# Expert rows through device memory, weights in 8 KB pieces, and six low parts on GpSimd, in a hybrid encoder step

## The chip, the cores and the metric

One of the eight cores of a Trainium2 chip runs the whole program. The metric is device time in microseconds, the median of three runs. A core has five engines with instruction streams of their own: TensorE (PE, matrix products), VectorE (DVE), ScalarE (ACT), GpSimd (POOL) and SyncE (SP, which only issues DMAs here). They wait for one another through semaphores. The work lies in SBUF (128 partitions) and in the eight PSUM banks P0 to P7, into which TensorE writes.

## The reference

One step of a two-layer encoder on 288 tokens (256 of a prompt, 32 of running streams), width 1024, all in float32. Layer 0 is a pooling mixer and a dense SwiGLU block of 2816 hidden columns; then keys and values are projected once; layer 1 is forgetting attention over them and a mixture of experts. The part that matters here is the last:

```python
def moe_swiglu(x, w_router, w_gu, w_down):
    logits = (x @ w_router).astype(jnp.float32)
    top_v, top_i = lax.top_k(logits, TOP_K)          # 2 of 8 experts for each token
    top_w = jax.nn.softmax(top_v, axis=-1)
    gates = jnp.sum(jax.nn.one_hot(top_i, N_EXPERTS) * top_w[..., None], axis=-2)
    out = jnp.zeros(x.shape, jnp.float32)
    for e in range(N_EXPERTS):
        out = out + gates[..., e:e + 1] * swiglu(x, w_gu[e], w_down[e])
    return out
```

`swiglu` is `(silu(x @ gate) * (x @ up)) @ down`. An expert's weights are 3 x 1024 x 2816 floats, 34.6 MB; the eight experts' 276.8 MB are most of what the kernel reads.

## The kernel before

Float32 products are made from three products of a faster format, float32r. Each operand is split into a high part (a copy into that format, made by ScalarE) and a low part (operand minus high part, a subtraction), and TensorE adds high x high, high x low and low x high (`three`, `products`, L540 is the one line where all products are recorded).

The order of the program is: norms and pooling, the dense block (22 column blocks, some 60 to 265 us), projections of queries, keys and values, attention of prompt and of streams, output projection, routing, then the experts. From about 557 us on, the experts run one after another in a loop (`Fori`) on every engine. An expert takes up to CAP = 128 tokens; if one had more, a second and third pass of the loop would run (they don't here).

An expert's work is cut into eleven units of 256 hidden columns (`BLK`). A unit is 24 gate-and-up products (512 columns wide, the row block `xh`, `xl` stationary, eight chunks of the width 1024), one activation on ScalarE (L1246), a multiplication on VectorE (L1676), two transposes (L938) with a split of the hidden block into `hTh` (ScalarE, L1232) and `hTl` (VectorE, L1659), and 12 down products, made one unit later. The weights come by SyncE in three DMAs of 1 MB a unit (gate, up, down; the first two in runs of 1 KB, the last in runs of 4 KB) into four ring places of 24 KB per partition. A split takes 2048 floats per partition, so a unit has three: the high part by ScalarE into `w_hi` (L1227), the low part by VectorE into `w_lo` (L1654). There are three buffers of each; which product must have ended before a buffer is written again is counted in semaphores (`e_ga`, `e_gb`, `e_dn`). The two first splits of each expert are made by GpSimd, high part (L510) and low part (L512), while the expert before ends; for the first expert they are made during the output projection.

Tokens reach an expert by one-hot products. VectorE builds two masks from each token's rank within the expert (`make`, L1703 and L1706: `Dx` scaled by the token's inverse norm, `Dg` by its gate). TensorE gathers the rows with 24 products of `htok` and `Dx` (`gather`), ScalarE and VectorE split them into `xh` (L1204) and `xl` (L1643). After the last unit, ScalarE copies the expert's output to `ytok` (L1255), TensorE turns it back to tokens with six products of `DgT` and `ytok`, and VectorE adds them into `acc` (L1689). Between two experts this chain stands on TensorE, in the order `turn`, `gather` of half the width, the last `down`, `gather` of the other half, six scatter products.

After the loop VectorE drains, and GpSimd stores `acc` (L530, L532). Earlier on GpSimd's queue: constants, small loads, low parts of the projections' weights (`p_low`, L461, first needed at the end of the dense block), stores of keys and values.

## Time and profile before

| | |
|---|---|
| three runs | 1421.46, 1423.52, 1423.75 us (median 1423.52) |
| span of the profiled execution, first to last instruction | 1421.5 us |
| its own time, beside the runs | equal to the lowest of them, 1421.46 us |
| busy, share of the span | PE 93%, DVE 73%, ACT 54%, POOL 17% |
| bytes moved by DMA | 339.25 MB, mean 239 GB/s |
| expert stage, first to last weight product | 557.24 to 1400.3 us |

Times in the profile are microseconds from the first instruction, unless marked ns. A matrix product's duration is modelled and overlaps the next one's, so the pace of products is read from their starts. PEld is the loading of stationary operands, which runs beside the products. An arrow in brackets names the engine that ended a wait.

### The profile page before, as it was taken

How to read it: one execution, taken by the hardware profiler on the slowest of the kernel's cores; microseconds unless marked ns; L12 is line 12 of the kernel's file. 1: busy time of each engine (PE TensorE's matmuls, PEld its weight loads, DVE VectorE, ACT ScalarE, POOL GpSimd, SP SyncE). 2: the span in 40 equal slices, each digit the busy share in tenths (PEclk: the TensorE clock that was granted, in tenths of full speed). 3: DMA queues.
4: the chain of work that ended last, by engine and by line, in shares of the span. 5: the costliest groups of instructions: out<-in, count | busy, mean ns of one | idle time of the engine just before them, and what ended most of it. 6: DMA issues, size and time to landing. Idle time of an engine off the chain costs nothing.

```text
span 1421.5 us, 19311 instructions
## 1 busy us (share of the span) xinstructions
PE 1324.2 (93%) x7035; PEld 1116.3 (79%) x7035; DVE 1036.3 (73%) x1216; ACT 768.0 (54%) x875; POOL 237.2 (17%) x108
## 2 busy tenths in 40 slices
PE   3899999788999897999999999999999999999996
PEld 2799999777987676887887887887887887887884
DVE  6744356599657435897897887887886897897884
ACT  3433345443432113774774774774774774774772
POOL 6000000424400040005005005005005005005000
PEclk8999999898999897999999999999999999999998
DMA  9545643313300172989989989989989989989981
GB/s 246 163 152 164 244 141 119 119 60 119 120 34 1 51 255 84 340 296 341 341 297 336 344 297 333 347 296 331 352 295 327 337 298 339 338 298 338 343 277 36
DMA packets 250948, 339.25 MB, mean 239 GB/s; under 512 B 8482, under 2 KB 212274, under 8 KB 250895
## 3 DMA queue, kind: packets, MB, share of 16 engines
q1 hardware_dynamic: 246318, 334.71, 69.4%
q0 software_dynamic: 1456, 3.83, 0.8%
q8 instruction: 33, 0.54, 0.2%
q10 hardware_dynamic: 3120, 0.01, 0.2%
q14 instruction: 21, 0.16, 0.0%
HBM read 334.84 MB, written 3.68 MB: 238 GB/s over the span
## 4 chain that ended last, share of the span: by engine, by line
PE 85%; DVE 10%; ACT 2%; issue 2%; DMA 0%; POOL 0%; DVEq 0%; SPq 0%; ACTq 0%; POOLq 0%
PE P L540 82%; DVE w_lo L1654 2%; PE P L938 1%; DVE rstd L1417 1%; ACT w_hi L1227 1%; DVE QS L1426 1%; DVE regE L1424 1%; PE P L755 1%; DMA regD<-in_state_pool 0%; DVE ring L1403 0%; PE P L558 0%; DVE regC L1431 0%; DVE rstd L1301 0%; DVE regB L1316 0%; DVE regE L1307 0%
## 5 line engine op out<-in xcount | busy, mean ns | idle before, releaser
L1654 DVE TENSOR_TENSOR w_lo<-ring,w_hi 128x2048 fp32r<-128x2048 f32 x248 | 587.1, 2367 | 90.3 <-ACT w_hi L1227 78.7
L1227 ACT ACTIVATE w_hi<-ring 128x2048 fp32r<-128x2048 f32 x248 | 474.5, 1913 | 69.3 <-PE P L540 69.3
L540 PE MATMUL P<-w_hi,xh 128*128 128x512 f32 x704 | 283.4, 403 | 2.6 <-DVE xl L1643 2.6
L540 PE MATMUL P<-w_hi,xl 128*128 128x512 f32 x704 | 276.0, 392 | 0.0
L540 PE MATMUL P<-w_lo,xh 128*128 128x512 f32 x704 | 275.7, 392 | 0.0
L540 PE MATMUL P<-uh,w_hi 128*128 128x288 f32 x656 | 199.7, 304 | 11.1 <-issue 3.9
L540 PE MATMUL P<-uh,w_lo 128*128 128x288 f32 x656 | 195.4, 298 | 0.0
L540 PE MATMUL P<-ul,w_hi 128*128 128x288 f32 x592 | 176.8, 299 | 0.0
L510 POOL TENSOR_TENSOR w_hi<-ring,ones 128x2048 fp32r<-128x2048 f32 x16 | 57.8, 3611 | 650.3 <-DMA ring<-in_w_moe_down 650.3
L540 PEld LDWEIGHTS P<-w_hi,xh 128*128 128x128 f32 x704 | 132.6, 188 | 33.3 <-issue 8.6
L540 PEld LDWEIGHTS P<-w_hi,xl 128*128 128x128 f32 x704 | 132.6, 188 | 28.1
L540 PEld LDWEIGHTS P<-w_lo,xh 128*128 128x128 f32 x704 | 133.0, 189 | 25.0
L540 PE MATMUL P<-w_hi,hTh 128*128 128x512 f32 x352 | 138.4, 393 | 13.7 <-DVE hTl L1659 13.7
L540 PE MATMUL P<-w_hi,hTl 128*128 128x512 f32 x352 | 137.9, 392 | 0.0
L540 PE MATMUL P<-w_lo,hTh 128*128 128x512 f32 x352 | 137.6, 391 | 0.0
L540 PEld LDWEIGHTS P<-uh,w_hi 128*128 128x128 f32 x656 | 125.0, 191 | 14.6 <-issue 9.3
L540 PEld LDWEIGHTS P<-uh,w_lo 128*128 128x128 f32 x656 | 125.9, 192 | 0.0
L540 PEld LDWEIGHTS P<-ul,w_hi 128*128 128x128 f32 x592 | 113.3, 191 | 0.2
L461 POOL TENSOR_TENSOR w_lo<-ring,w_hi 128x2048 fp32r<-128x2048 f32 x12 | 55.8, 4648 | 259.1 <-ACT w_hi L1080 259.1
L540 PEld LDWEIGHTS P<-w_hi,hTh 128*128 128x128 f32 x352 | 66.4, 189 | 28.5 <-DVE w_lo L1654 15.0
L512 POOL TENSOR_TENSOR w_lo<-ring,w_hi 128x2048 fp32r<-128x2048 f32 x16 | 86.7, 5417 | 1.3
L1232 ACT ACTIVATE hTh<-P 128x256 fp32r<-128x256 f32 x88 | 33.8, 384 | 85.0 <-PE P L938 85.0
(282 smaller groups left out, 1679.6 us busy)
## 6 DMA issues: line engine op xcount, KB each, us to landing
ring<-in_w_moe_gu SPq DMA_DIRECT2D x176, 1024.0 KB, 7.9
ring<-in_w_moe_down SPq DMA_DIRECT2D x88, 1024.0 KB, 11.4
ring<-in_w_ffn_gu SPq DMA_DIRECT2D x22, 1024.0 KB, 8.0
ring<-in_w_ffn_down SPq DMA_DIRECT2D x4, 2816.0 KB, 10.1
ring<-in_w_kvf SPq DMA_DIRECT2D x4, 2048.0 KB, 8.2
ring<-in_w_q SPq DMA_DIRECT2D x2, 2048.0 KB, 9.1
ring<-in_w_o SPq DMA_DIRECT2D x2, 2048.0 KB, 7.8
ring<-in_cache_k SPq DMA_DIRECT2D x1, 2048.0 KB, 8.0
```

What stands on the lines that cost most here:

```text
L461: pool.tensor_tensor(p_part(w_lo, g), p_raw(g), p_part(w_hi, g).bitcast(F32), ALU.subtract)\
L510: pool.tensor_tensor(w_hi[:, buf(q, 0), :], w, ones[:, 0:1].to_broadcast([128, 2048]), ALU.mult).then_inc(S("first_hi"), 1)
L512: pool.tensor_tensor(w_lo[:, buf(q, 0), :], w, w_hi[:, buf(q, 0), :].bitcast(F32), ALU.subtract)\
L540: return pe.matmul(out, lhsT, rhs, start=start, stop=stop, **kw)
L755: m = pe.transpose(P[3 + n % 2][:, 128 * t:128 * t + 128], Pp[:, n % 3, 128 * t:128 * t + 128], ident[:, :])
L938: m = pe.transpose(P[2][:, 128 * f:128 * f + 128], hm[:, uu % 2, 128 * f:128 * f + 128], ident[:, :])
L1227: act.activation(w_hi[:, buf(q, uu), :], ring[:, s, w:w + 2048], ACT.Copy).then_inc(S("w_hi"), 1)
L1232: act.activation(hTh[:, uu % 2].rearrange("p f n -> p (f n)"), P[2][:, 0:256], ACT.Copy)\
L1417: dve.reciprocal(rstd[:, i % 2, :], rms[:, i % 2, :]).then_inc(S("head_rstd"), 1)
L1424: dve.scalar_tensor_tensor(qz[ps, 2 * c + a, :], r[ps, :], gq8[ps, :], rstd[ps, i % 2, :], ALU.mult, ALU.mult).then_inc(S("q_a"), 1)
L1426: m = dve.scalar_tensor_tensor(QS[ps, c, q4:q4 + NS], r[ps, NP:TOK], gq8[ps, :], rstd[ps, i % 2, NP:TOK], ALU.mult, ALU.mult)
L1654: dve.tensor_tensor(w_lo[:, buf(q, uu), :], ring[:, s, w:w + 2048], w_hi[:, buf(q, uu), :].bitcast(F32), ALU.subtract)\
```

## The change

Rows no longer go through one-hot products. VectorE works out for each token and each of its two experts a row number (`dest_i`); ScalarE scales the rows (`urows`); GpSimd writes them with six indirect DMAs into a table in device memory (`x_rows`, filled with zeros by 48 DMAs from GpSimd early in the dense block, together with the second and third passes' part of `y_rows`). For each expert GpSimd loads a block of 128 rows, and TensorE transposes it (`x_turn`, eight transposes) in the middle of the expert before. An expert's output is copied out by ScalarE, which also issues the store to `y_rows`; after the last expert GpSimd gathers two rows for each token with six indirect DMAs, VectorE combines them with the gates, and SyncE stores the result in three parts.

The weights come in 33 pieces of 2048 floats per partition (8 KB) an expert, into eleven places over the same ring, in the order of use. The units are one of 256 hidden columns and five of 512, with gate and up as separate pieces, so that runs are 2 KB long (1 KB in the first unit). A piece is twelve products of 512 columns, or 24 of 256. Pieces 5, 11, 16, 22, 27 and 32 have their low parts made by GpSimd in a buffer pair of their own (`b_hi`, `b_lo`); the other 27 go through the three buffers of `w_hi` and `w_lo`, the high part three pieces ahead. GpSimd makes no high parts any more, and the first splits of an expert are no longer made by it. The dense block, the projections and attention are untouched, but for a VectorE wait for the fills ahead of the head norms and for the first expert's pieces, which are loaded as places come free during attention.

```diff
+RING = 11
+ROWS = PASSES * CAP
+UNITS = [(0, 256)] + [(256 + 512 * i, 512) for i in range(5)]
+
+
+def expert_pieces():
+
+
+    out = []
+    for u, (_, n) in enumerate(UNITS):
+        parts = n // 256
+        out += [("gate", u, q) for q in range(parts)] + [("up", u, q) for q in range(parts)]
+        if u:
+            out += [("down", u - 1, q) for q in range(UNITS[u - 1][1] // 256)]
+    return out + [("down", len(UNITS) - 1, q) for q in range(2)]
...
+PIECES = expert_pieces()
+NPIECE = len(PIECES)
+POOL_PIECES = (5, 11, 16, 22, 27, 32)
+BPIECES = len(POOL_PIECES)
+APIECES = NPIECE - BPIECES
+A_PIECES = [n for n in range(NPIECE) if n not in POOL_PIECES]
+A_OF = {n: a for a, n in enumerate(A_PIECES)}
+B_OF = {n: b for b, n in enumerate(POOL_PIECES)}
...
+        def piece_used(eng, it, n):
+
+            if n in B_OF:
+                eng.wait_ge(S("b_used"), it * BPIECES + (B_OF[n] + 1 + B_USED))
+            else:
+                eng.wait_ge(S("a_used"), it * APIECES + (A_OF[n] + 1 + A_USED))
+
+        def high_part(n):
+            return b_hi[:, :] if n in B_OF else w_hi[:, A_OF[n] % 3, :]
+
+        def low_part(n):
+            return b_lo[:, :] if n in B_OF else w_lo[:, A_OF[n] % 3, :]
...
+            def load_piece(e, n):
+
+                kind, u, q = PIECES[n]
+                base, width = UNITS[u]
+                if kind == "down":
+                    w = ins["w_moe_down"][0, bass.ds(e, 1)].rearrange("e (k p) n -> p (e k) n", p=128)
+                    at = base // 128 + 2 * q
+                    src, dst = w[:, at:at + 2, :], piece(n).rearrange("p (c n) -> p c n", c=2)
+                else:
+                    w = ins["w_moe_gu"][0, bass.ds(e, 1)].rearrange("e (k p) n -> p (e k) n", p=128)
+                    ks, at = 2048 // width, base + (FF if kind == "up" else 0)
+                    src = w[:, ks * q:ks * q + ks, at:at + width]
+                    dst = piece(n).rearrange("p (k n) -> p k n", k=ks)
+                sp.dma_start(dst, src).then_inc(S(landed(n)[0]), 16)
...
+                for n in range(NPIECE):
+                    before = n - RING
+                    if before >= 0:
+                        piece_split(sp, it, before)
                     else:
-
-                        v = earlier_user(uu)
-                        sp.wait_ge(S("w_lo"), it * SPLITS + (E_LO + split_no(2, v % BLK) - (SPLITS if v < 0 else 0)))
-                        if v == 0:
-                            sp.wait_ge(S("first_lo"), it * 2 + 2)
-                    s = EXP_SLOT[uu]
-                    wgu = ins["w_moe_gu"][0, bass.ds(e, 1)].rearrange("e (k p) n -> p (e k) n", p=128)
-                    wdn = ins["w_moe_down"][0, bass.ds(e, 1)].rearrange("e (k p) n -> p (e k) n", p=128)
-                    sp.dma_start(exp_gu[s][:, :, 0], wgu[:, :, 256 * uu:256 * uu + 256]).then_inc(S(f"arrived{s}"), 16)
-                    sp.dma_start(exp_gu[s][:, :, 1], wgu[:, :, FF + 256 * uu:FF + 256 * uu + 256])\
-                      .then_inc(S(f"arrived{s}"), 16)
-                    sp.dma_start(exp_dn[s], wdn[:, 2 * uu:2 * uu + 2, :]).then_inc(S(f"arrived{s}"), 16)
-
-            load_expert(0, 0)
+                        piece_split(sp, it - 1, before + NPIECE)
+                    load_piece(e, n)
...
+            zero_rows = QS[:, :, :].rearrange("p c n -> p (c n)")
+            for p in range(PASSES):
+                for e in range(NE + 2):
+                    pool.dma_start(x_rows[e, p], zero_rows).then_inc(S("filled"), 16)
+                for e in range(NE + 1 if p else 0):
+                    pool.dma_start(y_rows[e, p], zero_rows).then_inc(S("filled"), 16)
...
+            xflat = x_rows.rearrange("e s p n -> (e s p) n")
+            yflat = y_rows.rearrange("e s p n -> (e s p) n")
             for t in range(3):
-                pool.tensor_copy(acc[:, t, :], htok[:, t, :]).then_inc(S("acc_init"), 1)
-            with pool.Fori(1, NE) as e:
-                expert(e)
-            pool.wait_ge(S("most_ready"), 1)
+                r = 128 if t < 2 else NS
+                for i in range(2):
+                    pool.indirect_dma_start(xflat, bass.IndirectOffsetOnAxis(ap=dest_i[0:r, i, t:t + 1], axis=0),
+                                            urows[0:r, t, :], None).then_inc(S("scattered"), 16)
+            pool.wait_ge(S("scattered"), 96)
...
+            def expert(e, it, p):
+
+                pool.wait_ge(S("e_x"), it * 2 + 2 * (p + 1))
+                load_rows(e + 1, p)
+                for b, n in enumerate(POOL_PIECES):
+                    pool.wait_ge(S("b_hi"), it * BPIECES + (b + 1))
+                    pool.tensor_tensor(b_lo[:, :], piece(n), b_hi[:, :].bitcast(F32), ALU.subtract).then_inc(S("b_lo"), 1)
...
+            pool.wait_ge(S("routed"), LOWS)
+            for t in range(3):
+                r = 128 if t < 2 else NS
+                for i in range(2):
+                    pool.indirect_dma_start(yg[0:r, t, i, :], None, yflat,
+                                            bass.IndirectOffsetOnAxis(ap=dest_i[0:r, i, t:t + 1], axis=0))\
+                        .then_inc(S(f"gathered{t}"), 16)
...
+            def x_turn(num, first):
+
+                pe.wait_ge(S("x_rows"), num * 16 + 16)
+                if not first:
+                    pe.wait_ge(S("e_xl"), num * 2)
+                for half in range(2):
+                    for j in range(4):
+                        c = 4 * half + j
+                        m = pe.transpose(P[4 + half][:, CAP * j:CAP * j + CAP], xg[:, 128 * c:128 * c + 128], ident[:, :])
+                    m.then_inc(S("e_x"), 1)
...
+                    if n == last_of("gate", u) and kind == "gate" and u >= 1:
+                        turn(u - 1)
+                    if (kind, u, q) == ("down", 4, 0):
+                        turn(5)
+                    if n == last_of("down", 2):
+                        x_turn(it + (p + 1), False)
...
+            def y_copies(e, it, p):
+
+
+                act.wait_ge(S("b_used"), it * BPIECES + B_USED)
+                act.wait_ge(S("a_used"), it * APIECES + A_USED)
+                act.wait_ge(S("y_rows"), it * 16 + (16 * p + Y_ST))
+                for half in range(2):
+                    act.activation(ytok[:, 512 * half:512 * half + 512], P[(3, 6)[half]][:, :], ACT.Copy)\
+                        .then_inc(S("e_y"), 1)
+                act.wait_ge(S("e_y"), it * 2 + 2 * (p + 1))
+                act.dma_start(y_rows[bass.ds(e, 1), p].rearrange("e p n -> p (e n)"), ytok).then_inc(S("y_rows"), 16)
...
+                def high(n):
+
+                    piece_landed(act, it, n)
+                    if n in B_OF:
+                        act.wait_ge(S("b_used"), it * BPIECES + (B_OF[n] + B_USED))
+                        act.activation(b_hi[:, :], piece(n), ACT.Copy).then_inc(S("b_hi"), 1)
                     else:
-                        act.wait_ge(S("e_dn"), it * BLK + (E_DN + uu))
-                    s, w = EXP_SLOT[uu], 2048 * q
-                    act.activation(w_hi[:, buf(q, uu), :], ring[:, s, w:w + 2048], ACT.Copy).then_inc(S("w_hi"), 1)
-
-                def hidden_high(uu):
-                    act.wait_ge(S("e_t"), it * BLK + (E_T + uu + 1))
-                    act.wait_ge(S("e_dn"), it * BLK + (E_DN + uu - 1 if uu >= 1 else E_DN))
-                    act.activation(hTh[:, uu % 2].rearrange("p f n -> p (f n)"), P[2][:, 0:256], ACT.Copy)\
+                        a = A_OF[n]
+                        act.wait_ge(S("a_used"), it * APIECES + (a - 2 + A_USED))
+                        act.activation(w_hi[:, a % 3, :], piece(n), ACT.Copy).then_inc(S("a_hi"), 1)
+                        ahead = [m for m in POOL_PIECES if A_OF.get(m - 1) == a + 1]
+                        for m in ahead:
+                            high(m)
...
+                for a in range(3):
+                    high(A_PIECES[a])
+                y_copies(e, it, p)
+                for n, (kind, u, q) in enumerate(PIECES):
+                    if (kind, u, q) == ("down", 4, 0):
+                        hidden_high(5)
+                    if n in A_OF and A_OF[n] + 3 < APIECES:
+                        high(A_PIECES[A_OF[n] + 3])
+                    if kind == "gate" and n == last_of("gate", u):
+                        if u:
+                            hidden_high(u - 1)
+                        silu(u)
+                    if n == last_of("up", 5):
+                        piece_used(act, it, n)
+                        rows_high(it + (p + 1))
...
+            for i, mask in enumerate((m1, m2)):
+                then(dve.tensor_tensor(key[:, :, :], l2[:, :, :], mask[:, :, :], ALU.mult), R)
+                then(dve.tensor_reduce(dest[:, i, :], key[:, :, :], AX.X, ALU.add), R)
+            dve.tensor_copy(dest_i[:, :, :], dest[:, :, :]).then_inc(S("routed"), 1)
...
+                def low(a):
+
+                    dve.wait_ge(S("a_hi"), it * APIECES + (a + 1))
+                    dve.tensor_tensor(w_lo[:, a % 3, :], piece(A_PIECES[a]), w_hi[:, a % 3, :].bitcast(F32), ALU.subtract)\
+                        .then_inc(S("a_lo"), 1)
...
+                for a in range(3):
+                    low(a)
+                for n, (kind, u, q) in enumerate(PIECES):
+                    if (kind, u, q) == ("down", 4, 0):
+                        hidden_low(5)
+                    if n == last_of("up", u) and kind == "up":
+                        product(u)
+                    if n in A_OF and A_OF[n] + 3 < APIECES:
+                        low(A_OF[n] + 3)
+                    if kind == "gate" and n == last_of("gate", u) and u:
+                        hidden_low(u - 1)
+                    if n == last_of("up", 5):
+                        rows_low(it + (p + 1))
...
+                dve.wait_ge(S(f"gathered{t}"), 32)
+                then(dve.scalar_tensor_tensor(htok[0:r, t, :], yg[0:r, t, 0, :], tv[0:r, 5, t:t + 1], htok[0:r, t, :],
+                                              ALU.mult, ALU.add), "combine")
+                dve.scalar_tensor_tensor(htok[0:r, t, :], yg[0:r, t, 1, :], tv[0:r, 6, t:t + 1], htok[0:r, t, :],
+                                         ALU.mult, ALU.add).then_inc(S("y_done"), 1)
...
-                gather(0, it + (E_D + 2 + p), V + 1)
-                down(BLK - 1)
-                gather(4, it + (E_D + 2 + p), V + 1)
...
-            def make(e, want_aux, want_cur, wait_read):
-
-                dve.wait_ge(S("aux_pe"), want_aux)
-                dve.wait_ge(S("dispatch"), wait_read)
-                dve.tensor_copy(cur[:, 0:3], rank[:, bass.ds(e, 1), :].rearrange("p a t -> p (a t)")).then_inc(S("cur"), 1)
-                dve.tensor_copy(cur[:, 3:6], gate[:, bass.ds(e, 1), :].rearrange("p a t -> p (a t)")).then_inc(S("cur"), 1)
-                dve.wait_ge(S("cur"), want_cur)
-                for t in range(3):
-                    dve.tensor_scalar(Dg[:, t, :], slots_iota[:, :], cur[:, t:t + 1], cur[:, 3 + t:4 + t],
-                                      ALU.is_equal, ALU.mult)
-                for t in range(3):
-                    m = dve.tensor_scalar(Dx[:, t, :], slots_iota[:, :], cur[:, t:t + 1], rs_tok[:, t:t + 1],
-                                          ALU.is_equal, ALU.mult)
-                m.then_inc(S("dispatch"), 1)
```

## Rows read from the trace of the kernel before

**Rows 1.** The page: TensorE's busy time, and the chain that ended last by engine.

```profile
PE 1324.2 (93%) x7035; PEld 1116.3 (79%) x7035; DVE 1036.3 (73%) x1216; ACT 768.0 (54%) x875; POOL 237.2 (17%) x108
...
PE 85%; DVE 10%; ACT 2%; issue 2%; DMA 0%; POOL 0%; DVEq 0%; SPq 0%; ACTq 0%; POOLq 0%
```

**Rows 2.** Stretches: length, busy time by engine, granted clock, DMA share, GB/s.

```profile
557.20:1400.50 843.30, 829.55 (x3814) 667.11 (x3815) 704.87 (x598) 559.99 (x513) 127.54 (x28) 1.00 0.92 313
1007.60:1049.60 42.00, 42.00 (x192) 34.59 (x191) 37.64 (x26) 31.45 (x26) 0.00 (x0) 1.00 1.08 367
```

**Rows 3.** The chain that ended last, in order of time: start, us, what.

```profile
1313.62 8.19 PE P L540 x36
...
1322.03 8.19 PE P L540 x36
```

**Rows 4.** Timeline of TensorE: first products of experts 1, 2 and 8, last down product.

```profile
557.24 0.49 PE L540 MATMUL P<-w_hi,xh 128*128 128x512 f32 x1 [2.58 <-DVE xl L1643]
...
665.14 0.50 PE L540 MATMUL P<-w_hi,xh 128*128 128x512 f32 x1
...
1304.58 0.50 PE L540 MATMUL P<-w_hi,xh 128*128 128x512 f32 x1
...
1400.08 0.39 PE L540 MATMUL P<-w_hi,hTl 128*128 128x512 f32 x1
```

**Rows 5.** Stretches of the dense block (products of 288 columns).

```profile
120.00:140.00 20.00, 20.00 (x152) 20.00 (x151) 8.39 (x7) 7.25 (x7) 0.00 (x0) 1.00 0.54 177
60.00:265.00 205.00, 203.23 (x1519) 202.40 (x1518) 98.25 (x102) 84.44 (x103) 4.62 (x1) 1.00 0.50 170
```

**Rows 6.** Stretches in which weights of 2 KB and of 1 KB runs were landing.

```profile
368.00:372.00 4.00, 4.00 (x32) 3.88 (x30) 2.76 (x3) 3.21 (x5) 4.00 (x1) 1.00 1.05 403
...
600.00:602.00 2.00, 2.00 (x11) 1.65 (x10) 1.84 (x2) 0.98 (x3) 0.00 (x0) 1.00 1.10 349
```

**Rows 7.** Groups of instructions: busy us, mean ns of one, idle time before them.

```profile
L1654 DVE TENSOR_TENSOR w_lo<-ring,w_hi 128x2048 fp32r<-128x2048 f32 x248 | 587.1, 2367 | 90.3 <-ACT w_hi L1227 78.7
...
L1689 DVE TENSOR_TENSOR regE<-regE,P 128x512 f32<-128x512 f32 x32 | 20.5, 679 | 0.0
```

**Rows 8.** Timeline of ScalarE and VectorE away from a seam.

```profile
598.62 1.92 ACT L1227 ACTIVATE w_hi<-ring 128x2048 fp32r<-128x2048 f32 x1 [0.53 <-PE P L540]
...
600.58 2.29 DVE L1654 TENSOR_TENSOR w_lo<-ring,w_hi 128x2048 fp32r<-128x2048 f32 x1 [0.16 <-ACT w_hi L1227]
```

**Rows 9.** Timeline of GpSimd, then of VectorE, at the seam at 753 to 775 us.

```profile
753.98 3.60 POOL L510 TENSOR_TENSOR w_hi<-ring,ones 128x2048 fp32r<-128x2048 f32 x1 [87.87 <-DMA ring<-in_w_moe_down]
757.66 6.52 POOL L512 TENSOR_TENSOR w_lo<-ring,w_hi 128x2048 fp32r<-128x2048 f32 x1
...
767.81 4.56 POOL L512 TENSOR_TENSOR w_lo<-ring,w_hi 128x2048 fp32r<-128x2048 f32 x1
...
754.92 4.81 DVE L1654 TENSOR_TENSOR w_lo<-ring,w_hi 128x2048 fp32r<-128x2048 f32 x1 [1.20 <-ACT w_hi L1227]
...
759.98 1.11 DVE L1643 SCALAR_TENSOR_TENSOR xl<-P,g_ffn,xh 128x128 fp32r<-128x128 f32 x4
...
772.12 2.40 DVE L1654 TENSOR_TENSOR w_lo<-ring,w_hi 128x2048 fp32r<-128x2048 f32 x1
```

**Rows 10.** Timeline: single instructions of GpSimd and VectorE (routing at 544, end at 1413).

```profile
8.02 1.08 POOL L428 DMA_DIRECT2D g_kv<-in_g_kv_norm  x1 [0.30 <-POOL valid L424]
...
260.33 4.62 POOL L461 TENSOR_TENSOR w_lo<-ring,w_hi 128x2048 fp32r<-128x2048 f32 x1 [200.41 <-ACT w_hi L1080]
...
544.34 0.18 DVE L1633 SCALAR_TENSOR_TENSOR QS<-P,QS 128x24 f32<-128x24 f32 x1 [2.64 <-PE P L540]
...
1413.96 0.50 POOL L532 DMA_DIRECT2D out_y_sample<-regE  x1
```

**Rows 11.** The page: DMA issues, KB each, median us from issue to landing.

```profile
out_v_prompt<-regD POOLq DMA_DIRECT2D x1, 1024.0 KB, 4.6
out_k_prompt<-regE POOLq DMA_DIRECT2D x2, 512.0 KB, 8.8
```

More of the change, by code:

```diff
@@ L40, with last_of @@
 U_MOE = U_O + 2
-EXP_SLOT = [(U_MOE + u) % SLOTS for u in range(BLK)]
-def earlier_user(u):
-    same = [v for v in range(-BLK, u) if EXP_SLOT[v % BLK] == EXP_SLOT[u]]
-    return same[-1]
-def split_no(q, u):
-    if q < 2:
-        assert u
-        return 3 * u + q - 2
-    return min(3 * u + 3, SPLITS)
+RING = 11
[17 more added lines that the diff above has]
+B_OF = {n: b for b, n in enumerate(POOL_PIECES)}
+assert NPIECE % RING == 0 and APIECES % 3 == 0
+def last_of(kind, u):
+    return max(n for n, (k, v, _) in enumerate(PIECES) if (k, v) == (kind, u))
 def build_program(nc, ins, outs):
@@ L191, in arrived, with piece, landed, piece_landed @@
             eng.wait_ge(S(f"arrived{n % SLOTS}"), through(n))
-        def exp_arrived(eng, e, uu):
-            s = EXP_SLOT[uu]
-            base = through(max(n for n in range(U_MOE) if n % SLOTS == s))
-            per = [v for v in range(BLK) if EXP_SLOT[v] == s]
-            eng.wait_ge(S(f"arrived{s}"), e * (48 * len(per)) + (base + 48 * (per.index(uu) + 1)))
+        def piece(n):
+            return flat[:, 2048 * (n % RING):2048 * (n % RING) + 2048]
+        def landed(n):
+            i = n % RING
+            return (f"arrived{i}", through(max(v for v in range(U_MOE) if v % SLOTS == i))) if i < SLOTS else (f"landed{i}", 0)
+        def piece_landed(eng, it, n):
+            slot_sem, start = landed(n)
+            eng.wait_ge(S(slot_sem), it * (16 * NPIECE // RING) + 16 * (n // RING + 1) + start)
+        def piece_split(eng, it, n):
+            if n in B_OF:
+                eng.wait_ge(S("b_lo"), it * BPIECES + (B_OF[n] + 1))
+            else:
+                eng.wait_ge(S("a_lo"), it * APIECES + (A_OF[n] + 1))
+        def piece_used(eng, it, n):
[7 more added lines that the diff above has]
+            return b_lo[:, :] if n in B_OF else w_lo[:, A_OF[n] % 3, :]
+        RS_TOK, TOP2, MASKS, DEST, MOST, LOWS = range(1, 7)
+        A_USED, B_USED, SILU, HM, HTH, HTL, Y_ST = 3, 1, 2, 2, 1, 1, 16
         def used(eng, n):
@@ new lines, in _ @@
+            load_piece(0, 8)
+            sp.wait_ge(S("ss_mm"), 4)
+            load_piece(0, 6)
+            load_piece(0, 7)
+            sp.wait_ge(S("pvs_mm"), 4)
+            load_piece(0, 9)
+            load_piece(0, 10)
+            sp.wait_ge(S("wo_mm"), 4)
+            load_piece(0, 0)
+            sp.wait_ge(S("wo_mm"), 5)
+            load_piece(0, 1)
+            sp.wait_ge(S("wo_mm"), 8)
+            load_piece(0, 3)
+            load_piece(0, 4)
+            for n in range(RING, NPIECE):
+                piece_split(sp, 0, n - RING)
+                load_piece(0, n)
@@ L523, in _ @@
+            first_rows(0)
+            with pool.Fori(0, NE) as e:
+                expert(e, e, 0)
+            pool.wait_ge(S("routed"), MOST)
             n = pool.value_load(most_i[0:1, 0:1], min_val=0, max_val=TOK)
@@ L896, in _ @@
             m.then_inc(S("rank_mm"), 1)
-            def gather(first, want_d, want_v):
-                pe.wait_ge(S("dispatch"), want_d)
-                pe.wait_ge(S("aux_dve"), want_v)
-                b = P[5 + first // 4]
-                for j in range(4):
-                    c = first + j
-                    for t in range(3):
-                        m = mm(b[:, CAP * j:CAP * j + CAP], htok[:, t, 128 * c:128 * c + 128], Dx[:, t, :], t == 0, t == 2)
-                m.then_inc(S("aux_pe"), 1)
@@ L985, in first_gather @@
-            def first_gather(p):
-                for first in (0, 4):
-                    gather(first, NE * p + (E_D + 1 + p), NE * p * ITV + E_AUXV)
-            first_gather(0)
+            def x_turn(num, first):
[7 more added lines that the diff above has]
+                    m.then_inc(S("e_x"), 1)
@@ new lines, in _, with rows_high @@
+            act.wait_ge(S("routed"), TOP2)
+            act.activation(tv[:, 4, :], tv[:, 3, :], ACT.Exp).then_inc(S("e2_ready"), 1)
+            act.activation(silu_scratch[:, :], one[:, :], ACT.Silu)
+            def rows_high(num):
+                for half in range(2):
+                    act.wait_ge(S("e_x"), num * 2 + (half + 1))
+                    for c in range(4 * half, 4 * half + 4):
+                        m = act.activation(xh[:, c, :], P[4 + half][:, CAP * (c % 4):CAP * (c % 4) + CAP], ACT.Copy,
+                                           scale=g_ffn[:, 1, c:c + 1])
+                    m.then_inc(S("e_xh"), 1)
```

397 lines of the change are left out of this document (151 added, 246 removed).

## The prediction

> **What bounds the kernel now.** I read the page first: TensorE is busy 93% of the span, and the chain of work that ended last is 85% TensorE [rows 1]. A busy share proves little where products are pipelined and stages differ, so I went to the stretches. In the expert stage TensorE's clock is granted in full (1.00, the 2.4 GHz level), and a stretch between two seams is filled by TensorE while the DMA engines move 367 GB/s [rows 2]. The chain of waits gives the pace: 36 products take 8.19 us and the next 36 begin 8.41 us after the first [rows 3]. So a product of 512 columns costs 0.2275 us, the two transposes between make 0.22, and the eleven units of an expert 92.5 us. But from one expert's first product to the next expert's it is (1304.58 - 665.14) / 6 = 106.57 us [rows 4]. The 14.1 us between are the seam: masks, gathers, scatter products and the waits around them. That is what the change attacks. The span of this execution, 1421.5 us, equals the lowest of the three timed runs; the sum is made against it, and 2.0 us are added for the median, 1423.52.
>
> **What leaves TensorE.** Three mask transposes, 24 gather products and 6 scatter products per expert go. What stays is 33 pieces of twelve products (2.73 us each) and 22 transposes; what comes is 8 transposes of the next expert's rows, 0.88. Two pieces have 24 products of 256 columns: 288 columns take 20 / 152 = 0.1316 us [rows 5], so 256 take about 0.118 by the slope to 512, and the two pieces cost 0.2 us more. TensorE then needs 93.6 us an expert: 13 us x 8 = 104 us are to be had if nobody makes it wait.
>
> **Weights.** An expert's pieces are 34.6 MB, its rows in and out 1.05 MB. Loads with 2 KB rows (w_o, 368 to 372 us) ran at 403 GB/s, with 1 KB rows (gate and up, 600 to 602) at 349 [rows 6]. 31 pieces at 403, two at 349 and the rows at 400 make 89 us; everything at 349 makes 102. Both lie under the expert time found below, so transfers are counted at nothing; what covers them is the eleven places, and at 94 us an expert and 349 GB/s they would be the bound.
>
> **Splits.** Each piece needs a high part on ScalarE (1.92 us) and then a low part by subtraction: 2.29 us on VectorE, 4.56 on GpSimd when undisturbed [rows 8, 9]. 27 low parts stay on VectorE, 6 go to GpSimd, with a buffer pair of their own. VectorE's own sum is harmless: 27 x 2.29 and some 10 us of small ones (0.68 for 512 columns [rows 7]) are 72 of 93.6. The question is the two engines together, for the mean of today's low parts, 2.37 [rows 7], is above 2.29. Rows 9 answer it. GpSimd's high part ran from 753.98 to 757.58; VectorE's low part, begun at 754.92, ended at 759.73, 2.15 us after GpSimd's end. GpSimd's low part, begun at 757.66, ended at 764.18, 4.45 after VectorE's. At 772.12 a VectorE low part met the last 0.25 us of a GpSimd one (to 772.37) and ended 2.15 after it. One waits out the whole instruction of the other. VectorE's xl instructions, which read PSUM, run beside GpSimd undelayed.
>
> The Trainium skill says this too: "SBUF — State Buffer", section "SBUF: two separate sides", calls the shared port pair an exclusive lock, not a bandwidth split, which goes to whoever starts first when a VectorE instruction has two SBUF inputs and GpSimd reads SBUF. The trace agrees (2.15 us after the other's end); by that rule the sum is the one below. Were it an even sharing, the late low part of the walk would end at 10.4, not 11.05, the stall be 1.8, and the sum about 24 us less, 1410.
>
> **A walk round one GpSimd piece** (piece 11; the end of piece 6 is 0). There are three ordinary buffers, so ScalarE may split a piece three ahead when one is used up. High part of 9: 0.2 to 2.1; of 11: to 3.95; of 10: to 5.8. VectorE's low part of 9: 2.15 to 4.4. GpSimd asks at 4.0 and holds the port from 4.4 for 4.45 us, to 8.9. VectorE's low part of 10 comes at 5.8, waits to 8.9, ends at 11.05; its queue (the low part of 12, that of the hidden block) stands behind it. TensorE has done 7, 8, four transposes and 9 by 3 x 2.73 + 0.44 = 8.6 and waits 2.5 us for piece 10. GpSimd's own piece is in time; the piece *before* it is late. The stall refills the buffers, so the pieces behind run on. The same steps give 2.6 us for piece 5, and 1.6 for piece 22, which has the eight transposes before it. Pieces 16 and 27 come five after the last, not six: their high part waits for GpSimd's one buffer, GpSimd starts later, and 0.2 and 0.8 are left. At the expert's end, piece 32 is held up by the buffer of 27; VectorE's low part of 31 waits for GpSimd, and behind it stand eight xl instructions (2.25 us) and the low part of the last hidden block, which TensorE needs: 0.7 + 2.4. Together 10.8, and an expert takes 93.6 + 10.8 = **104.4** us, 2.2 under today's. Bounds: 0 (each wait hidden) and 16 (six of 2.6).
>
> **Start.** Today the first product is at 557.24 [rows 4], and VectorE reads the ranks at 544.34 [rows 10]. After: six small VectorE steps, 545.6; six indirect scatters issued by GpSimd. No row shows an indirect DMA. Plain ones keep GpSimd 0.50 to 1.08 us [rows 10]; I take 1.2, near the upper row because offsets are read (bounds 0.5 and 2.3): 552.9. Landing 4.6 (8.8 at the worst [rows 11]), 557.5; the load of the rows 0.6 + 4.6, 562.7; transposes 0.9; ScalarE's xh 2.3, 565.9. The first high part, made ahead on GpSimd today, is now queued behind xh: 1.9, and its low part 2.3: 570.1, or 12.9 later.
>
> **Tail.** Today the last down product starts at 1400.08 [rows 4], and the span ends 21.2 us after its 0.23. After: two copies 1.3; the store 0.5 + 4.6; six gathers 7.2; landing 4.6; two combines of 1,024 columns 2.4; the output 0.6 + 4.6. That is 25.8, or 4.6 more, with the same bounds on the indirect ones.
>
> **Fills.** 48 stores of 0.5 MB of zeros leave GpSimd from 60 us on. At 0.5 us each they are issued by 84; its next work is at 260.33 [rows 10]. 25 MB beside today's 170 GB/s in 60 to 265 us [rows 5] make 293 GB/s, under 400. So nothing; if each waited for the one before (4.6), 281, 21 us late.
>
> **Sum.** 570.1 + 8 x 104.4 + 1.3 (today too the first expert takes 665.14 - 557.24 = 107.9) + 25.8 = 1432.4; with 2.0 for the median **1434**, 0.7% above today. The 13 us an expert are there, and 10.8 go back to the port.
>
> **Rivals.** *The stalls are mostly hidden* (this one ends faster). It decides from 1.3 us an expert, for 8 x 1.3 is the 10.5 by which the sum is over. For it: GpSimd's buffer is a fourth beside three, and a request that comes a microsecond later misses VectorE's. Half the stalls: 1434 - 8 x 5.4 = 1391; none: 1348, or 1416 if weights came at 349. Against it: the three hand-overs agree to 0.01 us. Chance 0.27.
> *The round trips through device memory are long:* indirect issues at 2.3 (+13.2) and four landings at 8.8 (+16.8): 1464. For: a 0.5 MB store took 8.8. Against: it ran beside weight loads, these run alone. 0.16.
> *The fills hold up GpSimd:* 1455, and far more if each took 8.8. For: no row shows so many stores in a queue. 0.05.
> *The walk holds:* 0.52, own range 1418 to 1455.
>
> **The numbers.** Under 0.2% (2.8 us, about what three runs can tell) counts as the same. Faster is 0.27 and the low edge of the walk, 0.07: 0.34; same 0.07; slower 0.59. The range, 1380 to 1470, leaves out the rival with under two fifths of the stalls (0.12) and the ends of the slow ones (0.06).
>
> **What would show it.** Right: 104 us between experts; TensorE idle two to three microseconds before pieces 4, 10 and 21 and in the last unit, released by VectorE; VectorE low parts of 4 to 5 us beside GpSimd's; first product near 570; 26 us after the last. Wrong: 94 to 98 us between experts with all low parts at 2.3, or TensorE waiting behind ScalarE for a piece that has not landed.

## The result and the profile after

The changed kernel takes **1467.45 us**, the median of four runs (1466.86 to 1468.91), beside 1423.62 for the kernel before (1421.46 to 1423.75, four runs). The ratio is 1.0302 with a 95% interval of [1.0283, 1.0321]: slower, as forecast, by 43.8 us where 10.4 were forecast. The range held it; the size was off.

The page of the changed kernel: busy times, the chain that ended last, two groups (busy us, mean ns of one, idle time before).

```profile
PE 1277.4 (87%) x6747; PEld 1087.8 (74%) x6747; DVE 994.8 (68%) x981; ACT 777.0 (53%) x802; POOL 358.3 (24%) x187
...
PE 56%; DVE 22%; issue 10%; ACT 10%; DMA 1%; POOL 1%; DVEq 0%; ACTq 0%; POOLq 0%; SPq 0%
...
L1720 DVE TENSOR_TENSOR w_lo<-ring,w_hi 128x2048 fp32r<-128x2048 f32 x216 | 601.8, 2815 | 189.9 <-ACT w_hi L1298 188.8
...
L595 POOL TENSOR_TENSOR b_lo<-ring,b_hi 128x2048 fp32r<-128x2048 f32 x48 | 229.1, 4774 | 635.9 <-ACT b_hi L1294 635.9
```

TensorE's part of the chain fell from 85% [rows 1] to 56%; VectorE's rose from 10% to 22%, and ScalarE's and the "issue" share from 2% to 10% each. A low part on VectorE takes 2815 ns in the mean; the mean before was 2367 [rows 7]. All TensorE's waits over seven experts (655 to 1440 us) are for VectorE, in two groups (us in total, times, longest):

```profile
PE P L624 <- DVE w_lo L1720: 50.9, 35, 2.4
PE P L624 <- DVE hTl L1732: 21.3, 16, 2.1
```

TensorE's first product of the first and of the eighth expert's last hidden block:

```profile
670.43 0.49 PE L624 MATMUL P<-w_hi,hTh 128*128 128x512 f32 x1 [2.08 <-DVE hTl L1732]
...
1434.98 0.49 PE L624 MATMUL P<-w_hi,hTh 128*128 128x512 f32 x1 [2.11 <-DVE hTl L1732]
```

From one expert's last hidden block to the next one's it is (1434.98 - 670.43) / 7 = 109.2 us; before, from first product to first product, it was 106.57 [rows 4]. The first product of the experts starts at 565.78, 8.5 later than before, and 25.0 us pass from the end of the last one (1442.17) to the end of the span (1467.2).

Two timelines show one lock, that of piece 5 in the expert from 1005 us on. First VectorE's line, then GpSimd's:

```profile
1014.48 5.04 DVE L1720 TENSOR_TENSOR w_lo<-ring,w_hi 128x2048 fp32r<-128x2048 f32 x1 [1.26 <-ACT w_hi L1298]
...
1012.45 4.92 POOL L595 TENSOR_TENSOR b_lo<-ring,b_hi 128x2048 fp32r<-128x2048 f32 x1 [18.50 <-ACT b_hi L1294]
```

GpSimd ends at 1017.37, VectorE at 1019.52, 2.15 later: the figure of [rows 9] to the hundredth. At all 48 of GpSimd's turns VectorE's low part ends 2.13 to 2.16 us after GpSimd's. TensorE's timeline from there on:

```profile
1016.80 0.38 PE L1024 MATMUL P<-ident,hT 128*128 128x128 f32 x2
1019.57 0.79 PE L624 MATMUL P<-w_hi,xh 128*128 128x512 f32 x1 [2.39 <-DVE w_lo L1720]
1020.16 0.63 PE L624 MATMUL P<-w_lo,xh 128*128 128x512 f32 x1
1020.59 0.63 PE L624 MATMUL P<-w_hi,xl 128*128 128x512 f32 x1
1021.02 0.63 PE L624 MATMUL P<-w_hi,xh 128*128 128x512 f32 x1
...
1022.72 0.42 PE L624 MATMUL P<-w_lo,xh 128*128 128x512 f32 x1
1022.98 0.39 PE L624 MATMUL P<-w_hi,xl 128*128 128x512 f32 x1
```

The 2.39 us of idle time were forecast (2.6). What follows was not: the products start 0.43 apart, and 0.23 apart only from 1022.98 on. The windows say why (length, busy us of PE, PEld, DVE, ACT and POOL, then granted clock, DMA share, GB/s):

```profile
998.40:1003.40 5.00, 4.98 (x15) 3.96 (x16) 4.29 (x2) 0.34 (x1) 0.00 (x0) 0.66 1.07 396
1003.40:1008.40 5.00, 5.00 (x35) 4.61 (x34) 2.29 (x1) 2.66 (x3) 0.00 (x0) 1.00 0.96 346
...
1019.50:1024.50 5.00, 4.93 (x15) 3.95 (x16) 4.75 (x4) 0.56 (x2) 0.00 (x0) 0.67 0.76 241
1024.50:1029.50 5.00, 5.00 (x24) 4.13 (x23) 2.89 (x2) 1.52 (x1) 0.00 (x0) 1.00 1.05 404
```

A granted clock of 0.66 over 5 us is the 1.2 GHz level for some two thirds of that time. It comes right behind two of the longest waits, and it slows seven or eight products by 0.2 us each. TensorE's busy share hides this, for a product at half the clock is as "busy" as any. Its timeline of the whole expert stage holds 19 such runs of products: behind all eight waits of the last unit (2.1 us), six of eight before piece 4 (2.4) and five of eight before piece 10 (2.3), and behind none of the eight before piece 21 (1.47).

### The profile page after: what moved, and what is told of

Read it like the earlier page. It is cut to its first block, busy times and chain, and to the rows that moved or that the text cites. A ratio compares the mean times of both kernels' runs of the same rounds, so it can differ in the third digit from the quotient of the medians.

```text
span 1467.2 us, 18226 instructions
## 1 busy us (share of the span) xinstructions
PE 1277.4 (87%) x6747; PEld 1087.8 (74%) x6747; DVE 994.8 (68%) x981; ACT 777.0 (53%) x802; POOL 358.3 (24%) x187
## 4 chain that ended last, share of the span: by engine, by line
PE 56%; DVE 22%; issue 10%; ACT 10%; DMA 1%; POOL 1%; DVEq 0%; ACTq 0%; POOLq 0%; SPq 0%
PE P L624 54%; DVE w_lo L1720 13%; ACT w_hi L1298 6%; ACT b_hi L1294 2%; DVE rstd L1487 1%; DVE xl L1711 1%; DVE QS L1496 1%; DVE regE L1494 1%; PE P L839 1%; DMA ring<-y_rows,dest_i 1%; DMA regD<-in_state_pool 0%; ACT hT L1307 0%; POOL x_rows L577 0%; DVE hTl L1732 0%; PE P L642 0%
## 5 line engine op out<-in xcount | busy, mean ns | idle before, releaser
L1720 DVE TENSOR_TENSOR w_lo<-ring,w_hi 128x2048 fp32r<-128x2048 f32 x216 | 601.8, 2815 | 189.9 <-ACT w_hi L1298 188.8
L1298 ACT ACTIVATE w_hi<-ring 128x2048 fp32r<-128x2048 f32 x216 | 412.0, 1916 | 272.1 <-PE P L624 272.1
L595 POOL TENSOR_TENSOR b_lo<-ring,b_hi 128x2048 fp32r<-128x2048 f32 x48 | 229.1, 4774 | 635.9 <-ACT b_hi L1294 635.9
L624 PE MATMUL P<-w_hi,xh 128*128 128x512 f32 (+1 forms) x640 | 249.8, 390 | 63.7 <-DVE w_lo L1720 63.7
L624 PE MATMUL P<-w_lo,xh 128*128 128x512 f32 (+1 forms) x640 | 243.2, 380 | 0.0
L624 PE MATMUL P<-w_hi,xl 128*128 128x512 f32 (+1 forms) x640 | 242.8, 379 | 0.0
L624 PE MATMUL P<-w_lo,hTh 128*128 128x512 f32 x288 | 117.4, 408 | 0.0
L624 PE MATMUL P<-w_hi,hTl 128*128 128x512 f32 x288 | 117.1, 406 | 0.0
L1294 ACT ACTIVATE b_hi<-ring 128x2048 fp32r<-128x2048 f32 x48 | 91.7, 1911 | 24.3 <-PE P L624 24.3
L533 POOL TENSOR_TENSOR w_lo<-ring,w_hi 128x2048 fp32r<-128x2048 f32 x12 | 55.8, 4648 | 190.7 <-ACT w_hi L1137 190.7
L1410 DVE TENSOR_TENSOR w_lo<-ring,w_hi 128x2048 fp32r<-128x2048 f32 x22 | 50.3, 2292 | 25.9 <-ACT w_hi L1085 25.9
```

The lines of the kernel that those rows point to most:

```text
L533: pool.tensor_tensor(p_part(w_lo, g), p_raw(g), p_part(w_hi, g).bitcast(F32), ALU.subtract)\
L595: pool.tensor_tensor(b_lo[:, :], piece(n), b_hi[:, :].bitcast(F32), ALU.subtract).then_inc(S("b_lo"), 1)
L624: return pe.matmul(out, lhsT, rhs, start=start, stop=stop, **kw)
L1294: act.activation(b_hi[:, :], piece(n), ACT.Copy).then_inc(S("b_hi"), 1)
L1298: act.activation(w_hi[:, a % 3, :], piece(n), ACT.Copy).then_inc(S("a_hi"), 1)
L1410: dve.tensor_tensor(ffn_part(w_lo, f), ffn_raw(f), ffn_part(w_hi, f).bitcast(F32), ALU.subtract)\
```

## The experiments

The theory to be tested: GpSimd's subtraction keeps VectorE's waiting, TensorE waits for VectorE, and the longest of these waits bring the clock down. Ten runs follow; the kernel before, timed beside them, took 1425.1 to 1426.2 us.

**All low parts on VectorE.** `POOL_PIECES` is empty, so 33 pieces go through the three buffer pairs.

```diff
-POOL_PIECES = (5, 11, 16, 22, 27, 32)
+POOL_PIECES = ()
...
-                act.wait_ge(S("b_used"), it * BPIECES + B_USED)
```

> All 33 low parts of an expert go to VectorE, none to GpSimd; three buffer pairs. Theory (the port lock makes the stalls, and the stalls make the clock fall): no low part over 2.4 us, no wait of TensorE over 0.6 us, clock 1.00 throughout, 95 to 97 us an expert (93.2 of products and transposes, 1.3 of hand-overs, little more), 1467 - 8 x 13 = 1363, from 1350 to 1375. Rival, VectorE is too much loaded (33 x 2.29 + 10 = 86 of 95): waits on VectorE stay at several places, 101 us or more an expert, 1400 or more. Rival, the weights are the bound: TensorE waits for high parts of pieces that have not landed, 99 to 102 us an expert, 1385 to 1410.

Measured: 1356.38 us, ratio 0.9514 [0.9493, 0.9535], 111 us below the changed kernel. VectorE's group, TensorE's one remaining wait from 655 us on, and the window of one expert:

```profile
L1719 DVE TENSOR_TENSOR w_lo<-ring,w_hi 128x2048 fp32r<-128x2048 f32 x264 | 604.1, 2291 | 93.3 <-ACT w_hi L1297 93.1
...
PE P L624 <- DVE hTl L1731: 10.0, 8, 1.3
...
752.74:847.95 95.21, 93.96 (x450) 78.46 (x451) 83.65 (x54) 71.54 (x56) 0.53 (x1) 1.00 1.02 373
```

48 more low parts cost VectorE hardly anything in sum (604.1 us for 264; 601.8 for 216), since each is at 2291 ns again. Apart from the 1.25 us in each last unit, neither VectorE, busy 83.7 of 95.2 us, nor the transfers at 373 GB/s keep TensorE waiting, and the expert takes 95.2.

**Only the engine changed.** The fourth buffer pair and its order stay; VectorE makes `b_lo` behind the low part of the piece before.

```diff
-                for b, n in enumerate(POOL_PIECES):
-                    pool.wait_ge(S("b_hi"), it * BPIECES + (b + 1))
-                    pool.tensor_tensor(b_lo[:, :], piece(n), b_hi[:, :].bitcast(F32), ALU.subtract).then_inc(S("b_lo"), 1)
...
+                    n = A_PIECES[a] + 1
+                    if n in B_OF:
+                        dve.wait_ge(S("b_hi"), it * BPIECES + (B_OF[n] + 1))
+                        dve.tensor_tensor(b_lo[:, :], piece(n), b_hi[:, :].bitcast(F32), ALU.subtract).then_inc(S("b_lo"), 1)
```

> The fourth buffer pair, its order of high parts and its six pieces stay; only the subtraction of these six moves from GpSimd to VectorE, right behind the low part of the piece before. Theory: the engine is what costs, so as without GpSimd, 95 to 98 us an expert, 1350 to 1380. Rival, the order around the fourth buffer (a high part taken ahead of the piece before it) makes the waits: the waits of 2.3 us before pieces 4 and 10 stay, 104 us or more, 1430 or more.

Measured: 1413.89 us, ratio 0.9916 [0.9895, 0.9937]. Faster than the changed kernel by 54 us, but neither expectation. TensorE's waits from 655 us on, and three windows right behind the last unit's wait:

```profile
PE P L621 <- DVE hTl L1733: 47.9, 44, 2.6
...
768.20:773.20 5.00, 4.95 (x15) 4.01 (x16) 4.32 (x2) 0.34 (x1) 0.00 (x0) 0.66 0.78 264
871.60:876.60 5.00, 4.98 (x22) 4.14 (x23) 4.29 (x2) 1.92 (x1) 0.00 (x0) 1.00 0.78 271
973.40:978.40 5.00, 4.92 (x15) 3.98 (x16) 4.36 (x2) 0.48 (x1) 0.00 (x0) 0.69 0.81 262
```

The waits for `w_lo` are gone. New ones stand where the hidden block's low part is queued behind two or three low parts of 2.29 us in a row, and in the last unit behind two of them and the eight `xl`: an effect of this run's order. So an order can cost without any lock, which the theory had left out, but the waits at pieces 4, 10 and 21 belong to the lock. The windows add one thing: a wait of 2.54 us with GpSimd silent brought the clock down at 768 and 973, and one of 2.57 us at 871 did not. The fall comes from the idle time, not from the lock, and not every idle time of that length brings it.

**GpSimd writes, but does not read.** The six low parts are set to zero (all but 8 columns), so this kernel leaves out the low part of six pieces.

```diff
-                    pool.tensor_tensor(b_lo[:, :], piece(n), b_hi[:, :].bitcast(F32), ALU.subtract).then_inc(S("b_lo"), 1)
+                    pool.tensor_tensor(b_lo[:, 0:8], piece(n)[:, 0:8], b_hi[:, 0:8].bitcast(F32), ALU.subtract)
+                    pool.memset(b_lo[:, 8:2048].bitcast(F32), 0.0).then_inc(S("b_lo"), 1)
```

> GpSimd keeps its six turns an expert and its buffer, but sets the low part to zero instead of subtracting (only the first 8 of 2,048 columns are subtracted), so the low part of these pieces is left out of the product; its instruction reads no SBUF and takes 2 us. Theory, the lock needs GpSimd's reading: VectorE's low parts all at 2.3 us, 95 to 98 us an expert, 1350 to 1380. If writing alone locks for 2 us: low parts beside it up to 4.2 us, waits of some 0.5 us before pieces 4 and 10, 98 to 101 us, 1380 to 1410. Rival, what delays is the order around the buffer: as after, 1460.

Measured: 1354.04 us, from a single run, 95.2 us an expert. The two groups:

```profile
L1721 DVE TENSOR_TENSOR w_lo<-ring,w_hi 128x2048 fp32r<-128x2048 f32 x216 | 492.7, 2291 | 187.4 <-ACT w_hi L1299 187.4
...
L596 POOL MEMSET b_lo<- 128x2040 f32 x48 | 86.6, 1805 | 0.0
```

GpSimd has its six turns, its buffer and its place in the order, and VectorE's mean is 2291 ns. So neither the fourth buffer nor GpSimd's being there costs; its subtraction does. The memset is also shorter (1.8 against 4.8 us) and meets a low part of VectorE's at only 24 of its 48 turns, at 16 of them for 0.5 us. Held until 2.15 us after the memset's end, those 16 would take 2.65 us; the longest of all 216 takes 2.295. That it is the missing read, and nothing else by which a memset differs from a subtraction, is not shown.

**TensorE kept busy in the waits.** The changed kernel with products that nobody reads, 31 an expert, where the longest waits were.

```diff
+                    if n in (4, 10, 21):
+                        keep_busy(P[7 if n == 21 else 4][:, :], xh[:, 0:4, :], 5 if n == 21 else 9)
...
+                    if n == 31:
+                        keep_busy(P[0][:, :], hTh[:, 0, :, :], 8)
```

> The changed kernel, with 9, 9, 5 and 8 products of 512 columns whose result nobody reads, in front of the waits at pieces 4, 10, 21 and 31, where TensorE was idle 2.4, 2.3, 1.5 and 2.1 us. They take 2.0, 2.0, 1.1 and 1.8 us, so they delay nothing; nothing else moves. Theory (TensorE's clock falls after its longest idle times, which costs 4.3 to 5.9 us an expert beside the idle time itself): clock 1.00 throughout, no product of 512 columns 0.43 us after the one before, 104 to 105 us an expert, 1420 to 1433. Rival, the slow products after a wait have another cause (late operands, a pipeline filling): 1462 to 1470.

Measured: 1440.08 us, ratio 1.0102 [1.008, 1.0123], 27.4 us below the changed kernel; the expectation was 34 to 47 below, so the size was taken too high by a fifth or more. TensorE's timeline at the same piece 4, and the window of one expert:

```profile
1002.35 2.31 PE L624 MATMUL P<-xh 128*128 128x512 f32 x9
1004.99 0.50 PE L624 MATMUL P<-w_hi,xh 128*128 128x512 f32 x1 [0.33 <-DVE w_lo L1728]
1005.33 0.40 PE L624 MATMUL P<-w_lo,xh 128*128 128x512 f32 x1
1005.56 0.40 PE L624 MATMUL P<-w_hi,xl 128*128 128x512 f32 x1
...
985.42:1091.11 105.69, 102.83 (x481) 83.84 (x482) 83.82 (x48) 70.89 (x55) 29.14 (x7) 1.00 0.93 337
```

The locks are untouched, the clock is 1.00, none of the 19 runs of slow products is left, and an expert takes 105.7 us instead of 109.2. So 3.5 us of an expert were the clock's, and with the locks alone the kernel would still have been 1.0% slower than before.

**Three pieces on GpSimd**, `POOL_PIECES = (11, 22, 32)`.

> Three pieces of an expert on GpSimd (11, 22 and 32) instead of six; 30 on VectorE. Theory: the waits before pieces 10 and 21 and in the last unit stay (2.3, 1.5, 2.1 us and 0.6), those before 4, 15 and 26 go; with hand-overs and one or two falls of the clock (1.6 us each) 101 to 104 us an expert, 1400 to 1425, about halfway between none (1356) and six (1467). Rival, it is the use of a fourth buffer at all that costs: 107 us an expert or more, 1450. Rival, what costs is one place alone: within 10 us of 1356 or of 1467.

Measured: 1442.11 us, ratio 1.0112 [1.0095, 1.0129]: outside the theory's numbers. Pieces 10 and 21 cost their 2.32 and 1.48 us, but the last unit's wait is 5.07 us. VectorE, GpSimd and TensorE there:

```profile
978.06 5.31 DVE L1720 TENSOR_TENSOR w_lo<-ring,w_hi 128x2048 fp32r<-128x2048 f32 x1 [0.72 <-ACT w_hi L1298]
983.29 2.14 DVE L1711 SCALAR_TENSOR_TENSOR xl<-P,g_ffn,xh 128x128 fp32r<-128x128 f32 x8
985.36 0.67 DVE L1732 TENSOR_TENSOR hTl<-P,hTh 128x512 fp32r<-128x512 f32 x1
...
976.30 4.91 POOL L595 TENSOR_TENSOR b_lo<-ring,b_hi 128x2048 fp32r<-128x2048 f32 x1 [25.88 <-ACT b_hi L1294]
...
986.16 0.79 PE L624 MATMUL P<-w_hi,hTh 128*128 128x512 f32 x1 [5.07 <-DVE hTl L1732]
```

Without piece 27's turn VectorE asks 1.76 us after GpSimd has begun (2.73 with six pieces: 991.58 after 988.85), so its low part waits longer (5.31 us; 4.04 with six pieces), and TensorE, not held up at pieces 26 and 29, is there sooner. So an expert has 8.9 us of waits with three pieces where it had 9.9 with six (1.25 us of the last unit's stand without GpSimd too): a lock costs by what is queued behind it, not by its count. The clock fell behind all eight waits of 5.07 us and behind four of the eight before piece 10; an expert takes 106.2 us.

**GpSimd later.** Its subtraction also waits for VectorE's low part of the piece before.

```diff
                     pool.wait_ge(S("b_hi"), it * BPIECES + (b + 1))
+                    pool.wait_ge(S("a_lo"), it * APIECES + (A_OF[n - 1] + 1))
```

> As changed, six pieces on GpSimd, but its subtraction waits until VectorE has the low part of the piece before. It then asks about 1.5 to 2 us later and the piece before is in time. Theory (the lock is still taken for 4.5 us, only at another moment): VectorE's next low part and GpSimd's own become late instead: waits of TensorE for b_lo of 1 to 2 us, none before pieces 4, 10, 21; 99 to 104 us an expert, 1390 to 1430. If a later request misses VectorE altogether, as the rival of the forecast had it: 95 to 98 us, 1356 to 1380. If the lock only moves with no gain: 1450 to 1475.

Measured: 1494.52 us, ratio 1.047 [1.0448, 1.0492], worse than every expectation. TensorE's waits from 655 us on, and GpSimd's turn for piece 5:

```profile
PE P L625 <- POOL b_lo L596: 56.7, 36, 3.5
PE P L625 <- DVE hTl L1733: 39.4, 22, 2.0
...
916.28 6.51 POOL L596 TENSOR_TENSOR b_lo<-ring,b_hi 128x2048 fp32r<-128x2048 f32 x1 [14.63 <-DVE w_lo L1721]
```

VectorE's next low part stood ready, so now GpSimd waits first (6.51 us, some two more than its own 4.5) and its late `b_lo` stops TensorE for 3.5; VectorE is held up behind it all the same.

**The rows in halves.** Without GpSimd's low parts, the 1.25 us wait of the last unit was left. Half of the next expert's `xh` and `xl` moves behind the last hidden block.

```diff
                     if n == last_of("up", 5):
-                        rows_low(it + (p + 1))
+                        rows_low(it + (p + 1), (0,))
+                    if n == last_of("up", 5) + 1:
+                        rows_low(it + (p + 1), (1,))
```

ScalarE's `rows_high` is split in the same way.

> Without GpSimd's low parts, and xh and xl of the next expert in two halves: the first four transposes' parts before the last hidden block's low part, the other four behind the low part of piece 32. Theory: the wait of 1.25 us in the last unit goes to 0.2 or less, a wait of up to 0.5 before the next expert's first piece comes in its place, 94.0 to 95.0 us an expert, 1346 to 1356. If VectorE is so full there that the wait only moves: 95.2 us, 1356.

Measured: 1347.32 us, ratio 0.9443 [0.9427, 0.9458]. One expert's window:

```profile
757.00:851.18 94.18, 93.97 (x452) 78.50 (x451) 83.59 (x54) 71.64 (x55) 0.53 (x1) 1.00 1.03 379
```

TensorE is busy 93.97 of 94.18 us. A repeat gave 1347.23:

> The run with the rows in halves once more, beside the one above on the same chip: 1345 to 1349, first product near 567.

**The first splits early.** To shorten the start, the first expert's high and low parts go before `xh` and `xl`.

```diff
+            expert(0, 0, 0, True)
+            with act.Fori(1, NE) as e:
...
                 for a in range(3):
                     low(a)
+                if first:
+                    rows_low(0)
```

> As the run with the rows in halves, and the first expert's three high and low parts are made before its rows' xh and xl (its pass through the loop is written out on ScalarE and VectorE, the other seven stay a loop). Theory: first product 2 to 3 us earlier, 1343 to 1354, 2 to 3 us below the run with halves alone.

Measured: 1353.07 us, ratio 0.9483 [0.9465, 0.9501]: 6 us slower than the halves alone, and the first product came at 570.27, 3.3 later than theirs. VectorE, then GpSimd's first three scatters and its row load:

```profile
543.76 6.70 DVE L1723 TENSOR_TENSOR w_lo<-ring,w_hi 128x2048 fp32r<-128x2048 f32 x3
...
543.83 3.15 POOL L577 DMA_INDIRECT x_rows<-regE,dest_i  x1 [56.05 <-DVE most_i L1703]
547.29 1.82 POOL L577 DMA_INDIRECT x_rows<-regE,dest_i  x1 [0.30 <-issue]
549.41 1.88 POOL L577 DMA_INDIRECT x_rows<-regE,dest_i  x1 [0.30 <-issue]
...
561.93 0.57 POOL L582 DMA_DIRECT2D regE<-x_rows  x1 [7.05 <-DMA x_rows<-regE,dest_i]
```

Beside VectorE's subtractions the first scatter takes GpSimd 3.15 us instead of 1.06, the next two 1.8 to 1.9 instead of 1.0; the fourth, behind the subtractions' end at 550.46, takes 0.96 again. The finished low parts also release weight loads (3.15 MB in 540 to 566 us). They can't have slowed the first scatter, for SyncE issues the first of them at 546.08, and 543 to 546 us moved 3 GB/s. But the DMA engines moved 413 GB/s in 551 to 561, and the last scatter has landed 7.05 us after the end of its issue instead of 2.27; that the loads made it late is likely, and not shown apart. The Trainium skill ("SBUF — State Buffer", section "SBUF: two separate sides") describes such a trap: while VectorE runs an instruction in a 2-port performance mode, GpSimd can't write the descriptors of a DMA that it issues, and the DMA looks blocked. The trap doesn't name two-input subtractions; the trace shows a like delay of the issue beside them (3.15 us).

The cure: high parts early on ScalarE, but no low part before the rows have landed.

```diff
+                if first:
+                    dve.wait_ge(S("x_rows"), 16)
+                    low(0)
+                    rows_low(0)
```

> As the run with the rows in halves, and the first expert's three high parts are made early on ScalarE, but VectorE makes no low part before the rows have landed from device memory; then one low part goes ahead of xl. If VectorE's early low parts and the loads that they release are what held up the scatters in the run with the early start, the six scatters are back at 1.2 us apart, the first product comes 2 to 3 us before that of the rows in halves (564 instead of 567), and the time is 2 to 3 us lower, 1344 to 1346. If ScalarE's early high parts held them up: the scatters stay late, first product near 570, 1350 to 1353.

Measured: **1344.75 us**, the median of five runs, ratio 0.9438 [0.9425, 0.9451], the fastest version found, 2.5 us below the repeat of the halves, whose first product came at 565.05. The scatters are 1.17 to 1.37 us apart again:

```profile
545.12 1.06 POOL L577 DMA_INDIRECT x_rows<-regE,dest_i  x1 [56.15 <-DVE most_i L1703]
...
562.90 0.58 PE L624 MATMUL P<-w_hi,xh 128*128 128x256 f32 x1 [2.75 <-DVE xl L1714]
```

So it was VectorE's early low parts, with the loads that they release, and not ScalarE's early high parts. How much each of the two cost is not separated.

## Why the prediction was right in sign and wrong in size

**The step that failed** is the expert time, 93.6 + 10.8: it priced a stall at its idle time alone, with every product at the full clock. Measured, it is 109.2, which the runs split so. TensorE without stalls: 94.2 (rows in halves), forecast 93.6. The stalls: 105.7 - 94.2 = 11.5 (kept busy in the waits), forecast 10.8. The clock: 109.2 - 105.7 = 3.5, forecast nothing. The missing term is most of the error, about 27 of the 33 us by which 1434 was short. The kernel before held a hint of the term, though not of its size. One window of it, right behind a wait of 1.87 us at 1079.09:

```profile
1079.00:1084.00 5.00, 4.92 (x17) 4.03 (x18) 0.98 (x4) 0.36 (x1) 5.00 (x2) 0.66 1.05 366
```

It had one such fall in the six experts between [rows 4]'s; the changed kernel has two or three in each. The prediction read the clock as 1.00 in the mean of the whole stage, in which one fall is lost, and in a stretch without waits [rows 2].

**Luck.** That the time lies within 1380 to 1470 doesn't speak for the sum. The walk's own range ended at 1455; the upper end of the whole took in the long round trips (1464) and the held-up fills, and neither happened.

**The walk was right.** Idle before pieces 4, 10, 15, 21 and 26 and in the last unit: 2.39, 2.32, 0.33, 1.47, 0.77, and 0.57 + 2.08; forecast 2.6, 2.5, 0.2, 1.6, 0.8, and 0.7 + 2.4. In sum 9.9 against 10.8. A wait costs more than its idle time, though: idle time is counted from a product's modelled end, 0.39 us after its start, where the next could start after 0.23, and the product behind a wait is followed after 0.33 instead of 0.23. With these 0.26 us for each of the seven waits the sum is 11.7, beside the 11.5 above. The exclusive port held at each place; VectorE waits out the whole subtraction. The prediction calls three hand-overs of [rows 9] in agreement to 0.01 us; only two of them are of this kind (2.15 and 2.15), the third is GpSimd waiting for VectorE (4.45).

**What the removal of the one-hot products gives** was right too: 13 us an expert were to be had, and 106.6 - 94.2 = 12.4 came once nobody waited.

**Transfers and fills at nothing:** right. At 379 GB/s an expert of 94.2 us still doesn't wait for a piece. The fills took longer to issue than forecast: GpSimd stood idle for 38.6 us among them, with no releaser shown, and issued the last at 129 us instead of 84. But its next work began at 260.53 (260.33 before) and was not late.

**Start and tail:** 565.78 against 570.1 and 25.0 against 25.8. Of 1.2 us for an indirect DMA, 0.86 to 1.06 were the issue and 0.30 the gap; the last one had landed 2.4 us after its issue, where 4.6 was taken. Against this the first eight transposes took 1.97 us instead of 0.9, at a granted clock of 0.50: the same missing term in small.

**The balance:** first to last product 876.4 instead of 836.5, +39.9; start -4.3; tail -0.8; from this execution's span to the median time +0.3 instead of +2.0, -1.7. Together +33.1 on 1434.4: 1467.5. The last term is small because this execution was the slowest of the four; in every run with both on record the time is 1.6 to 2.1 us over its own span, so the span of 1421.5 before, set equal to the lowest time, is not the same quantity.

**The rivals.** Mostly hidden stalls: no, and the later request on which this rested made it worse (1494.52). Long round trips: no, the first product came 4.3 us before the forecast. Fills that make GpSimd's next work late: no.

## What to carry over

Price a wait of TensorE by what it does to the clock as well: in this kernel a wait of some 2 us cost often 1.6 us more, and the busy share doesn't show it; look at the granted clock in windows of a few microseconds behind each wait. Giving part of a stream of two-input subtractions from VectorE to GpSimd saves VectorE nothing here (601.8 us for 216, 604.1 for 264), and what it costs is set by what is queued behind the waiting one. An engine's work done early can be dear through what runs beside it and what it releases: here a DMA issue of another engine and the weight loads, 6 us together.
